# One scratch tile instead of two in the transposes through DRAM, and their readers moved to earlier weight slots

### Which function is being tuned?

```python
merged = (gates[:, :, 0] * (y_rw @ w_lift[l, 0])
          + gates[:, :, 1] * (y_gdn @ w_lift[l, 1]))
h = h + merged @ w_out[l]
h = h + _memory_cross_attention(h, mem, mem_q_norm[l], mem_kv_norm[l], w_mq[l], w_mk[l], w_mv[l], w_mo[l])

def _memory_cross_attention(h, mem, q_norm, kv_norm, w_mq, w_mk, w_mv, w_mo):
    B_, T, _ = h.shape
    hq = _rmsnorm(h, q_norm)
    mkv = _rmsnorm(mem, kv_norm)
    q = (hq @ w_mq).reshape(B_, T, MEM_HEADS, MEM_HEAD_DIM)
    k = (mkv @ w_mk).reshape(B_, -1, MEM_HEADS, MEM_HEAD_DIM)
    v = (mkv @ w_mv).reshape(B_, -1, MEM_HEADS, MEM_HEAD_DIM)
    s = jnp.einsum("bthd,bmhd->bhtm", q, k).astype(jnp.float32) * (MEM_HEAD_DIM ** -0.5)
    p = jax.nn.softmax(s, axis=-1).astype(v.dtype)
    o = jnp.einsum("bhtm,bmhd->bthd", p, v).reshape(B_, T, D_MODEL)
    return o @ w_mo
```

### What was edited?

Three things change. `hid_dram` loses one of its two tiles, so a store may start only when the four reads of the transpose before it have landed, and one semaphore now counts the store and the reads (80 for each transpose). The splits of the merged branches go to earlier weight slots. The splits of the `qnorm` chunks move two slots forward, ScalarE's from the first slot of product c to the seventh of product c - 1, VectorE's from the second to the eighth.

```diff
-        hid_dram = nc.dram_tensor("hid_dram", (2, P, 1024), F32, kind="Internal").ap()
+        hid_dram = nc.dram_tensor("hid_dram", (P, 1024), F32, kind="Internal").ap()
 ...
         def turn_out(pool, d, s=None, dst=None):
 
-            scratch = hid_dram[d % 2]
             pool.wait_ge(sem("hid_turned"), d + 1)
-            nc.gpsimd.dma_start(scratch, hid_t[:, :, :, :].rearrange("p b m j -> p (b m j)")).then_inc(sem("hid_stored"), 16)
-            pool.wait_ge(sem("hid_stored"), 16 * d + 16)
             if d > 0:
-                pool.wait_ge(sem("hid_moved"), 64 * d)
+                pool.wait_ge(sem("hid_moved"), 80 * d)
+            nc.gpsimd.dma_start(hid_dram[:, :], hid_t[:, :, :, :].rearrange("p b m j -> p (b m j)")).then_inc(sem("hid_moved"), 16)
+            pool.wait_ge(sem("hid_moved"), 80 * d + 16)
 ...
         def block_turn(dve, d, src):
 
             if d > 0:
-                dve.wait_ge(sem("hid_stored"), 16 * d)
+                dve.wait_ge(sem("hid_moved"), 80 * (d - 1) + 16)
 ...
         def nat_turn(dve, d, n):
             dve.wait_ge(nat_ready, n + 1)
             if d is not None:
-                dve.wait_ge(sem("hid_stored"), 16 * d)
+                dve.wait_ge(sem("hid_moved"), 80 * (d - 1) + 16)
 ...
         def plain_hi(act, tag, c, dst):
-            act.wait_ge(sem("hid_moved"), 64 * place(tag, c) + 64)
+            act.wait_ge(sem("hid_moved"), 80 * place(tag, c) + 80)
 ...
 # lift_act
                     split_hi(act, la["slot"], j)
+                    if c > 1 and j == 2:
+                        plain_hi(act, "merged", c - 2, mhi[:, 4 * c - 8:4 * c - 4, :])
 ...
-                    if c > 1 and j == 2:
-                        plain_hi(act, "merged", c - 2, mhi[:, 4 * c - 8:4 * c - 4, :])
             for j in range(6):
                 split_hi(act, prods["out"][0]["slot"], j)
-                if j == 2:
+                if j == 0:
                     plain_hi(act, "merged", 2, mhi[:, 8:12, :])
 ...
 # lift_dve
                     split_lo(dve, la["slot"], j)
+                if c > 1:
+                    plain_lo(dve, "merged", c - 2, mhi[:, 4 * c - 8:4 * c - 4, :], mlo[:, 4 * c - 8:4 * c - 4, :])
                 if c > 0:
                     branch(c - 1, 1)
                     merge(c - 1)
 ...
                 if c > 0:
                     branch(c, 0)
-                if c > 1:
-                    plain_lo(dve, "merged", c - 2, mhi[:, 4 * c - 8:4 * c - 4, :], mlo[:, 4 * c - 8:4 * c - 4, :])
             for j in range(RING):
                 split_lo(dve, prods["out"][0]["slot"], j)
-                if j == 3:
+                if j == 1:
                     plain_lo(dve, "merged", 2, mhi[:, 8:12, :], mlo[:, 8:12, :])
 ...
 # attn_act, in the loop over the key and value products
-                    if 3 <= c < NDC + 3 and j == 0:
-                        x_moved_hi(act, "qnorm", c - 3, "mem_q_norm")
+                    if 2 <= c < NDC + 2 and j == 6:
+                        x_moved_hi(act, "qnorm", c - 2, "mem_q_norm")
 ...
 # attn_dve, in the same loop
-                    if 3 <= c < NDC + 3 and j == 1:
-                        x_moved_lo(dve, "qnorm", c - 3, "mem_q_norm")
+                    if 2 <= c < NDC + 2 and j == 7:
+                        x_moved_lo(dve, "qnorm", c - 2, "mem_q_norm")
```

More of the change, by code:

```diff
@@ L547, in turn_out @@
                 nc.gpsimd.dma_start(landing[rows, :, :, :].rearrange("p q m j -> p q (m j)"),
-                                    scratch.rearrange("(q i) e -> i q e", q=4)[:, :, 256 * b:256 * b + 256]).then_inc(sem("hid_moved"), 16)
+                                    hid_dram.rearrange("(q i) e -> i q e", q=4)[:, :, 256 * b:256 * b + 256]).then_inc(sem("hid_moved"), 16)
         def place(tag, c):
@@ L625, in hidden_hi @@
         def hidden_hi(act, tag, i, dst):
-            act.wait_ge(sem("hid_moved"), 64 * (moved[tag + "act"] + i) + 64)
+            act.wait_ge(sem("hid_moved"), 80 * (moved[tag + "act"] + i) + 80)
             nc.scalar.activation(by_token(dst), hidden, ACT.Copy).then_inc(hi_ready, 1)
@@ L1930, in scores @@
                 pe.wait_ge(xf_ready, th + g + 1)
-                pe.wait_ge(sem("hid_moved"), 64 * place("mk", g) + 64)
+                pe.wait_ge(sem("hid_moved"), 80 * place("mk", g) + 80)
                 if g > 0:
```

### What did one profiled run look like?

One profiled execution on the slowest core, in us unless ns is written; L12 is line 12 of the kernel. 1 busy time (PEld: TensorE's weight loads), 2 busy tenths in 40 slices (PEclk: granted clock), 3 DMA queues, 4 the chain that ended last, 5 costly groups with the idle time before them and its releaser, 6 DMA issues.

```text
span 2660.8 us, 36324 instructions
## 1 busy us (share of the span) xinstructions
PE 2635.0 (99%) x14357; PEld 2173.0 (82%) x14357; DVE 1551.0 (58%) x1788; ACT 1218.4 (46%) x1395; POOL 161.8 (6%) x300
## 2 busy tenths in 40 slices
PE   8999999999999999999999999999999999999998
PEld 7888888888888777888888888888888888888886
DVE  5555555555467786848656766555555555555444
ACT  5444444444456456355445544433444444444443
POOL 2000000000000000000001112000100000000000
PEclk9999999999999999999999999999999999999999
DMA  7767677767666554444488779654866767677664
GB/s 227 225 210 224 214 220 216 217 208 210 194 204 204 181 177 151 151 156 131 153 278 267 234 242 286 202 154 133 243 201 210 223 210 223 210 222 226 193 194 146
DMA packets 275178, 543.50 MB, mean 204 GB/s; under 512 B 21660, under 2 KB 32064, under 8 KB 274672
## 3 DMA queue, kind: packets, MB, share of 16 engines
q1 hardware_dynamic: 250256, 469.69, 57.2%
q0 software_dynamic: 19872, 62.66, 8.1%
q10 hardware_dynamic: 4928, 9.45, 1.0%
HBM read 506.05 MB, written 35.67 MB: 204 GB/s over the span
## 4 chain that ended last, share of the span: by engine, by line
PE 48%; DMA 2%; DVE 2%; issue 2%; ACT 1%; POOL 0%; DVEq 0%; POOLq 0%; ACTq 0%
PE pp L327 15%; PE pp L329 15%; PE pp L328 15%; DMA raw<-in_w_lift 1%; DMA xq<-hid_dram 1%; PE pa L1952 1%; PE pb L1937 1%; DVE wlo L288 1%; DMA hid_dram<-hid_t 0%; ACT whi L283 0%; POOL xq L547 0%; DMA gs<-proj 0%; PE pa L380 0%; PE pa L949 0%; PE pa L1502 0%
## 5 line engine op out<-in xcount | busy, mean ns | idle before, releaser
L288 DVE TENSOR_TENSOR wlo<-raw,whi 128x1024 fp32r<-128x1024 f32 (+1 forms) x888 | 1078.9, 1219 | 937.2 <-ACT whi L283 930.0
L283 ACT ACTIVATE whi<-raw 128x1024 fp32r<-128x1024 f32 (+1 forms) x888 | 935.3, 1056 | 1302.6 <-PE pp L329 1243.5
L327 PE MATMUL pp<-whi,xhi 128*128 128x512 f32 (+1 forms) x2208 | 869.2, 394 | 0.7 <-DVE xlo L411 0.7
L328 PE MATMUL pp<-whi,xlo 128*128 128x512 f32 (+1 forms) x2208 | 857.3, 388 | 0.0
L329 PE MATMUL pp<-wlo,xhi 128*128 128x512 f32 (+1 forms) x2208 | 857.3, 388 | 0.0
L327 PEld LDWEIGHTS pp<-whi,xhi 128*128 128x128 f32 x2208 | 414.6, 188 | 92.7 <-issue 7.2
L329 PEld LDWEIGHTS pp<-wlo,xhi 128*128 128x128 f32 x2208 | 414.6, 188 | 86.1
L328 PEld LDWEIGHTS pp<-whi,xlo 128*128 128x128 f32 x2208 | 414.8, 188 | 82.1
L327 PE MATMUL pp<-whi,hhi 128*128 128x512 f32 x704 | 273.9, 389 | 0.0
L328 PE MATMUL pp<-whi,hlo 128*128 128x512 f32 x704 | 273.9, 389 | 0.0
L329 PE MATMUL pp<-wlo,hhi 128*128 128x512 f32 x704 | 273.9, 389 | 0.0
(11 more groups left out here) (431 smaller groups left out, 2030.2 us busy)
## 6 DMA issues: line engine op xcount, KB each, us to landing
raw<-in_ffn_w_gate SPq DMA_DIRECT2D x176, 512.0 KB, 3.6
raw<-in_ffn_w_up SPq DMA_DIRECT2D x176, 512.0 KB, 4.4
raw<-in_ffn_w_down SPq DMA_DIRECT2D x176, 512.0 KB, 3.9
raw<-in_w_in SPq DMA_DIRECT2D x144, 512.0 KB, 3.7
hid_dram<-hid_t POOLq DMA_DIRECT2D x43, 512.0 KB, 3.3
xq<-hid_dram POOLq DMA_DIRECT2D x156, 128.0 KB, 4.9
raw<-in_w_lift SPq DMA_DIRECT2D x32, 512.0 KB, 6.1
raw<-in_w_out SPq DMA_DIRECT2D x32, 512.0 KB, 5.4
```

What stands on the lines that cost most here:

```text
L283: nc.scalar.activation(whi[:, s, :, 0:width], raw[:, s, :, 0:width], ACT.Copy).then_inc(whi_ready, 1)
L288: nc.vector.tensor_tensor(wlo[:, s, :, 0:width], raw[:, s, :, 0:width], whi[:, s, :, 0:width].bitcast(F32), ALU.subtract).then_inc(wlo_rea ...
L327: nc.tensor.matmul(out, a_hi[:, k0 + k, tok], w_hi, start=first, stop=False)
L328: nc.tensor.matmul(out, a_lo[:, k0 + k, tok], w_hi, start=False, stop=False)
```

### What were the times without the change?

| | before |
| --- | --- |
| median of three runs | 2663.45 us (2662.56 to 2663.57) |
| the profiled execution's own time | 2662.56 us |
| its span in the profile | 2660.8 us |
| TensorE matmul busy | 2635.0 us (99%) |
| VectorE busy | 1551.0 us (58%), a weight split 1219 ns in the mean |
| ScalarE busy | 1218.4 us (46%), a weight split 1056 ns in the mean |
| GpSimd busy | 161.8 us (6%) |
| TensorE granted clock, mean | 0.998 |

### What happened to the run time?

Slower: a run takes 0.54% more time than it did.

The changed kernel took 2677.63 us (median of 5 runs, 2675.05 to 2682.86) against 2663.45 us: 14.2 us slower, a ratio of 1.0054 with an interval of 1.0039 to 1.0068. The profiled execution took 2678.46 us with a span of 2676.7 us, 15.9 us more than the span before.

What follows compares the result with a forecast made beforehand. The prediction took TensorE, busy 99% of the span, to bound the kernel. A 4.3 us stall at the last `qnorm` chunk, less 0.4 us won, made about 4 us more: 2667.4 us, between 2662.3 and 2672.5 us.

Steps and rivals of the forecast that it cites:

- TensorE bounds the kernel, so earlier splits win next to nothing: Whole kernel: TensorE is busy 99% of the span; only its 0.4 us wait for the last merged chunk can be won.
- In the merge I expect no cost.: Merged branches: the earlier split releases `xq` earlier, and a transpose fits well between two chunks; no cost.
- One tile makes a transpose a serial trip of 13.0 us, two of which outlast a product of 21.8 us: Key and value products: 6.3 + 1.6 + 5.1 us per trip; two trips take 26 us, so GpSimd falls behind.
- The chunks before it just fit: Key and value products: the `qnorm` chunks before the last one arrive just in time, with no stall claimed.
- the last alone stalls for 4.3 us: Last `qnorm` chunk: its weight slot is ready at 1679.1 us, TensorE begins it at 1674.8 us, a 4.3 us stall.
- five serial trips: Key and value products: five more trips after the second head's keys land near 1610.1 us, ending at 1675.1 us.
- The strongest way to a slower time: Key and value products: each of the five trips takes 1 us longer under the weight loads, giving 2672.4 us.

### Why was the prediction wrong?

**The main cause.** Two stages lost time: the key and value products, and the lift stage, from the first lift matmul to the first of the output product. Of the 14.2 us, 9.4 us come from the one scratch tile and the early `qnorm` splits acting together: a kernel with just these two took 2674.25 us against 2664.9 us, while the tile alone cost 3.1 us and the early splits alone nothing measurable (2664.65 us). One tile makes the last `qnorm` chunk land late, the splits now ask for it two weight slots sooner and hold up the slots behind them until it has landed, and in the changed kernel TensorE came to the slot behind that chunk 8.6 us late. Another 3.4 us come from the early splits of the merged branches, which alone took 2668.26 us. The two sum to 12.8 us; the remaining 1.4 us are less than the intervals of these numbers (each about 2.6 us to either side or more).

**TensorE bounds the kernel, so earlier splits win next to nothing.** Right. The only wait that could be won, 0.4 us for the last merged chunk, is gone, and the output product took 1.3 us less. That this comes of the earlier merged splits is not shown: with them alone the output product took 0.4 us less, and with the one tile and the early `qnorm` splits, the merged splits left in place, 1.4 us less.

**"In the merge I expect no cost."** This step failed: it put the cost at nothing, and the lift stage lost 7.5 us in the changed kernel, 4.5 us with the early merged splits alone. The prediction saw that the early split releases `xq` earlier and counted that as harmless. It was the harm: GpSimd's reads of the next merged chunk, and the 1 MB of gate data that it fetches after them, no longer waited for VectorE and were issued 2.9 us sooner, beside weight loads that the ring of four slots was waiting for. In the kernel with the early merged splits alone the slowest of four such loads took 12.7 us to land instead of 7.6 us, and TensorE ran out of split weights at the last lift product. The obvious other reading, that the early split delays VectorE's next slots by 1.2 us, is not the main cause: with that delay alone, made by doing the merge's addition twice, the kernel took 2663.61 us against 2663.07 us, while with the earlier transfers and a split of only 0.29 us it took 2667.04 us. The split's own time adds to the collision, in one trace of each kernel: with the split cut to 0.29 us TensorE's wait in the stage was 1.85 us, with the whole split 2.56 us. The other 3.0 us of the changed kernel's 7.5 us are not explained by a run: they are mostly a wait of 1.25 us two products earlier, a wait 0.24 us longer at the last product and 1.0 us more of slow matmuls behind it. GpSimd's stores of the stage waited there for VectorE, not for reads of the one tile. That all queues meet is also what the Trainium skill says, in "DMA: Bandwidth & Descriptors", section "Issuing engines are not separate DMA queues": whichever engine starts them, DMAs run on the same 16 DMA engines and interleave. The trace agrees: beside GpSimd's transfers the four loads took 8.5 us in the median instead of 6.3 us.

**One tile makes a transpose a serial trip of 13.0 us, two of which outlast a product of 21.8 us.** Right: in the changed kernel the seven distances between the eight stores add up to 88.3 us, 12.6 us each. That the size fits so well is in part luck. From a store to the first read behind it took 4.9 us in the mean and not 6.3 us, from there to the next store 7.7 us and not 6.7 us.

**"The chunks before it just fit", and the last alone stalls for 4.3 us.** The way of the loss was right, ScalarE held up by a chunk that lands late, but this is the term that was mis-sized: the key and value products lost 10.2 us. The forecast counted five serial trips from the landing of the second head's keys in the kernel before, at 1610.1 us, 63.4 us after the first key matmul. With one tile the transposes up to there are serial too, and the last of the four reads landed 6.8 us after its issue even in the kernel before, where the forecast reckoned with the median of a read, 5.1 us. These lines of the changed kernel, whose first key matmul starts at 1553.6 us, show it (start us, duration us, idle time before): the store that follows those keys, ScalarE's turn at the last chunk, TensorE's start on the slot behind it.

```profile
1620.76 0.56 POOL L538 DMA_DIRECT2D hid_dram<-hid_t  x1 [4.03 <-DMA kt_m<-hid_dram]
...
1686.00 1.71 ACT L589 ACTIVATE xhi<-xq,prm 128x256 fp32r<-128x256 f32 x4 [7.16 <-DMA xq<-hid_dram]
...
1689.96 0.80 PE L327 MATMUL pp<-whi,nhi 128*128 128x512 f32 x1 [3.56 <-DVE wlo L288]
```

The five trips began 67.2 us after the first key matmul, 3.8 us later than forecast, and took 65.2 us, where 65.0 us had been forecast; so close a fit is luck as well, as with the one tile alone the same five took 60.6 us.

TensorE came to the slot behind the last chunk 136.4 us after that matmul, instead of 127.8 us in the kernel before (at 1674.6 us): 8.6 us late. The slow matmuls behind this wait, 1.7 us, make up the rest of the 10.2 us.

The chunks before it did not fit either: behind the second and third TensorE was 0.3 and 3.7 us late. These delays do not add to the 8.6 us, because from the second store on GpSimd waited for its own transfers alone, so that each chunk's landing fixed by itself how late TensorE was behind it.

ScalarE waited 3.0, 4.9, 5.6 and 7.2 us for the four chunks. After each of the last three waits it split four slots in one burst, and after two of these bursts it waited for the value weights, 19.5 us in eight waits, where before it waited for none of them. VectorE stood 7.4 us in two waits, until delayed stores had read `hid_t`. The ring had lost its lead, but none of these waits ended last: ahead of each late slot ScalarE waited for the chunk.

**TensorE's clock was not in the sum.** After the two longest waits the granted clock fell. The windows of the changed kernel (start and end us, length, busy us of TensorE, weight loads, VectorE, ScalarE and GpSimd, then granted clock, DMA share, GB/s):

```profile
1448.00:1452.00 4.00, 1.20 (x6) 0.73 (x5) 3.94 (x4) 2.87 (x4) 0.56 (x1) 0.88 0.22 84
1452.00:1458.00 6.00, 6.00 (x15) 4.67 (x16) 4.17 (x4) 0.66 (x1) 2.20 (x4) 0.51 1.00 315
1458.00:1464.00 6.00, 6.00 (x28) 4.94 (x27) 1.23 (x1) 0.63 (x2) 0.00 (x0) 1.00 1.04 271
```

TensorE stood 2.8 us at the end of the first stretch, ran the second at 0.51 of full speed, the 1.2 GHz level, with 15 matmuls instead of 28, and then was back at 2.4 GHz. On its timeline:

```profile
1451.78 0.77 PE L327 MATMUL pp<-whi,yhi 128*128 128x512 f32 x1 [2.80 <-DVE wlo L288]
1452.35 0.63 PE L328 MATMUL pp<-whi,ylo 128*128 128x512 f32 x1
1452.77 0.63 PE L329 MATMUL pp<-wlo,yhi 128*128 128x512 f32 x1
...
1457.47 0.57 PE L328 MATMUL pp<-whi,ylo 128*128 128x512 f32 x1
```

From 1451.78 to 1457.47 us thirteen matmuls were started, 0.44 us apart in the mean, where at full speed they are 0.227 us apart: 2.7 us lost. With the waits of 1.25 and 2.80 us that is 6.8 of the stage's 7.5 us. In the key and value products TensorE's waits were 0.3, 2.1, 0.3 and 3.6 us, 6.3 us in all, and the slow matmuls after the longest added 1.7 us in the same reckoning; the rest of the 10.2 us lies in shorter gaps at the starts of slots, such as 0.50 us instead of 0.227 us at 1638.15 us. The two levels and the distance at the lower one are as the Trainium skill has them, in "TensorE: Matmul & The Clock Gate", section "Wait — 56ns, not 53.3ns?": 426.7 ns for 512 columns at 1.2 GHz; the trace has 0.42 to 0.43 us from one matmul to the next.

**The strongest way to a slower time.** It was given as longer trips, with 2672.4 us. The five trips were not longer (65.2 us). The time came from the second stage, from the late start of the trips and from TensorE's clock, and lay above the range.

### What carries over to other kernels?

When a change makes overlapped steps serial, count the serial chain from its first step under the change, and not from a time read in the old trace: that time still has the overlap in it. Here the chain's last five steps came out within 0.2 us in sum, and its start was 3.8 us off. Where such a chain alone decides when each reader may go on, the last reader's lateness is the loss, and the stalls before it are part of it, not an addition.

A reader that comes earlier also releases its buffer earlier, and whatever hangs on that buffer, transfers above all, moves with it. Ask what those transfers will then run beside, before calling an earlier release harmless.

Two changes that cost little alone may cost together: a longer transport and a less patient reader each used up the same slack.

### What did the runs show of the hardware?

Some short waits of TensorE cost more than their length, and not all alike: waits of 2.80 and 3.56 us in the changed kernel, and of 2.56 us with only the merged splits early, were followed by some microseconds at the lower clock (0.51, 0.58 and 0.62 granted over the stretch behind them), one of 2.15 us in the changed kernel was not. The length alone did not decide it: in the kernel with early transfers and a short VectorE split a wait of 1.97 us, 16 us after one of 1.85 us, was followed by 0.62 over 4.5 us.

In these transposes the last of four reads that go out together landed well behind the median of one: the forecast took 5.1 us from its issue, and in the changed kernel, from the end of the four issues to the next store, which waits for all of them, GpSimd stood 4.0 to 7.3 us, so that a train took 6.2 to 9.7 us.
